# Second block: time steps beside the z columns, two PSUM banks for turned probabilities, taps split by tile, feed-forward products ahead of the taps

**Profiler page.** The page is one execution under the profiler, slowest core; times in us unless marked ns, Lnnn a source line. Parts: engine busy times, 40 slices in busy tenths (PEclk is TensorE's granted clock), DMA queues, the critical chain, the costliest instruction groups (busy, mean ns, idle before and its releaser), DMA issues.

```text
span 2577.9 us, 33803 instructions
## 1 busy us (share of the span) xinstructions
PE 2379.3 (92%) x13080; PEld 1980.6 (77%) x13080; DVE 1779.2 (69%) x2739; ACT 1298.3 (50%) x2066; POOL 987.1 (38%) x632
## 2 busy tenths in 40 slices
PE   6989989999998889999988999999999889999998
PEld 5777767887877667777876767798778767677987
DVE  4677659964777669967677566677475775666783
ACT  5445554444455454445545455565455454555653
POOL 1342256631432445534433354233344333532332
PEclk9999999999999999999999999999999999999999
DMA  5245459973344459864533325455545332254553
GB/s 184 82 123 155 134 169 340 330 234 107 105 130 143 154 196 310 295 211 148 172 100 97 100 84 164 141 163 166 172 151 169 105 93 97 82 164 139 163 168 134
DMA packets 260543, 410.89 MB, mean 159 GB/s; under 512 B 12704, under 2 KB 135840, under 8 KB 260256
## 3 DMA queue, kind: packets, MB, share of 16 engines
q1 hardware_dynamic: 245952, 355.78, 44.3%
q0 software_dynamic: 14432, 52.96, 5.8%
HBM read 407.65 MB, written 1.05 MB: 159 GB/s over the span
## 4 chain that ended last, share of the span: by engine, by line
PE 50%; DVE 30%; ACT 11%; issue 6%; POOL 1%; DMA 1%; DVEq 0%; SPq 0%; ACTq 0%
PE bank L626 49%; DVE arena L1745 7%; DVE w_lo L1719 7%; ACT w_hi L1164 5%; DVE tmp L1745 3%; DVE tmp L1737 2%; DVE prob L1745 2%; DVE arena L1737 2%; ACT prob L1167 1%; DVE probT L1745 1%; PE bank L698 1%; ACT arena L1166 1%; ACT L1166 1%; DVE prob L2348 1%; POOL w_lo L2500 1%
## 5 line engine op out<-in xcount | busy, mean ns | idle before, releaser
L626 PE MATMUL bank<-w_hi,arena_r 128*128 128x512 f32 (+1 forms) x3584 | 1154.9, 397 | 56.8 <-ACT arena L1166 17.2
L2500 POOL TENSOR_TENSOR w_lo<-raw,w_hi 128x1024 fp32r<-128x1024 f32 (+1 forms) x240 | 594.0, 2475 | 919.9 <-ACT w_hi L1164 919.5
L1164 ACT ACTIVATE w_hi<-raw 128x1024 fp32r<-128x1024 f32 (+1 forms) x672 | 695.8, 1050 | 488.7 <-PE bank L626 476.5
L1719 DVE TENSOR_TENSOR w_lo<-raw,w_hi 128x1024 fp32r<-128x1024 f32 x432 | 610.8, 1422 | 455.3 <-ACT w_hi L1164 444.5
L626 PEld LDWEIGHTS bank<-w_hi,arena_r 128*128 128x128 f32 x3584 | 680.0, 191 | 219.7 <-DVE w_lo L1719 27.1
L626 PE MATMUL bank<-arena_r,w_hi 128*128 128x256 f32 x3648 | 682.8, 289 | 19.9 <-POOL w_lo L2500 10.6
L626 PE MATMUL bank<-w_lo,arena_r 128*128 128x512 f32 (+1 forms) x1792 | 700.2, 391 | 0.0
L626 PEld LDWEIGHTS bank<-arena_r,w_hi 128*128 128x128 f32 x3648 | 577.3, 194 | 44.6 <-issue 24.5
L626 PE MATMUL bank<-arena_r,w_lo 128*128 128x256 f32 x1824 | 519.7, 285 | 0.0
L626 PEld LDWEIGHTS bank<-w_lo,arena_r 128*128 128x128 f32 x1792 | 342.5, 191 | 65.2 <-issue 0.5
L626 PEld LDWEIGHTS bank<-arena_r,w_lo 128*128 128x128 f32 x1824 | 353.9, 194 | 0.0
(11 more groups left out here) (195 smaller groups left out, 2310.3 us busy)
## 6 DMA issues: line engine op xcount, KB each, us to landing
raw<-in_w_in SPq DMA_DIRECT2D x284, 512.0 KB, 3.7
raw<-in_w_up SPq DMA_DIRECT2D x132, 512.0 KB, 4.6
arena<-in_w_ada POOLq DMA_DIRECT2D x96, 512.0 KB, 6.3
raw<-in_w_down SPq DMA_DIRECT2D x88, 512.0 KB, 4.7
raw<-in_w_gate SPq DMA_DIRECT2D x44, 512.0 KB, 5.4
raw<-in_w_out SPq DMA_DIRECT2D x32, 512.0 KB, 4.2
raw<-in_w_so SPq DMA_DIRECT2D x32, 512.0 KB, 4.3
raw<-in_w_ro SPq DMA_DIRECT2D x16, 512.0 KB, 4.8
```

The lines of the kernel that those rows point to most:

```text
L626: return e.matmul(out, lhsT, rhs, start=start, stop=stop, skip_group_check=skip)
L1164: return e.activation(out, in_, func, scale=scale)
L1719: e.tensor_tensor(w_lo[u % SPLIT][:, 0:n * width], raw[u % RAW][:, 0:n * width], h.bitcast(F32), ALU.subtract).then_inc(*up("lo_by_vector" ...
L2500: e.tensor_tensor(w_lo[u % SPLIT][:, 0:n * width], raw[u % RAW][:, 0:n * width], h.bitcast(F32), ALU.subtract).then_inc(*up("lo_by_gpsimd" ...
```

**Starting point.**

| | us |
|---|---|
| median of 3 runs | 2569.14 (2569.04 to 2576.24) |
| profiled execution, own time | 2579.7 |
| its span | 2577.9 |
| TensorE busy | 2379.3 (92%) |
| VectorE busy | 1779.2 (69%) |
| ScalarE busy | 1298.3 (50%) |
| GpSimd busy | 987.1 (38%) |
| granted TensorE clock, mean | 0.976 |

**Reference program.**

```python
proj = h @ w_in[l]
q, k, v, iq, ik, iw, z, xbc, dt_raw, ga, gm = jnp.split(proj, SPLIT_POINTS, axis=-1)
o_attn = dsa_attention(q, k, v, iq, ik, iw, n_keep) @ w_attn_o[l]      # 16 heads of 64
xbc = jax.nn.silu(causal_dwconv(xbc, ssm_conv_w[l], ssm_conv_b[l]))    # 4 taps, 3072 channels
dt = jax.nn.softplus(dt_raw.astype(jnp.float32) + dt_bias[l].astype(jnp.float32))
a_dt = (dt * a_cont).reshape(...)
y = ssd_scan(xs * dt_g, a_dt, bm, cm)                                  # needs cumsum(a_dt)
y = y * jax.nn.silu(z)
...
u = causal_dwconv(h @ w_up[l], ffn_conv_w[l], ffn_conv_b[l])           # 3 taps, 5632 channels
val, gate = jnp.split(u, 2, axis=-1)
x = x + g2 * ((jax.nn.silu(gate) * val) @ w_down[l])
```

**Patch.** Four things change. The time steps, but for their first step, are woven into the z columns that end before the scan (`z_a`), and no longer into attention; the silu of xbc is woven there too. The turned probabilities alternate between banks 5 and 7, so turning waits for the copy of two heads before; the turned time steps, also in bank 7, wait for the last of these copies. The six taps of a pair of xbc tiles are issued in two halves: those of the second tile come after the next unit's low part. In the feed-forward, the product of the tile before stands in front of the gate's taps and not behind them.

```diff
-        weave(stage("attention", l), (filler, 0.8), (steps, 0.4))
+        some(steps, 1)
+        weave(stage("attention", l), (filler, 0.8))
+        run(filler)
+        silu = stage("xbc_silu", l)
+        weave(stage("linear", l, "z_a"), (silu, 0.5), (steps, 1.5))
+        run(silu)
         run(steps)
-        run(filler)
-        z = stage("linear", l, "z_a")
-        silu = stage("xbc_silu", l)
-        for _ in range(3):
-            next(silu, None)
-            some(z, 2)
-        run(silu)
-        run(z)
...
-                        q.wait_ge(*(at("attention probT", l, h - 1) if h else at("bank read", last_in_5[l])))
+                        q.wait_ge(*(at("attention probT", l, h - 2) if h > 1 else (at("bank read", last_in_5[l]), at("head copied", l, 7))[h]))
...
-                                    done = e.transpose(banks[5][:, kt, t * P:(t + 1) * P],
+                                    done = e.transpose(banks[5 + 2 * (h % 2)][:, kt, t * P:(t + 1) * P],
...
-                q.wait_ge(*at("head copied", l, 7))
+                q.wait_ge(*at("attention probT", l, AH - 1))
...
-                        act(pt[:, 0, :], banks[5][:, 0, :], ACT.Copy)
-                        act(pt[:, 1, P:S], banks[5][:, 1, P:S], ACT.Copy).then_inc(
+                        act(pt[:, 0, :], banks[5 + 2 * (h % 2)][:, 0, :], ACT.Copy)
+                        act(pt[:, 1, P:S], banks[5 + 2 * (h % 2)][:, 1, P:S], ACT.Copy).then_inc(
...
+                late = None
                 for step in groups(l, name, name in ("conv_a", "dt", "xbc_a", "xbc_b")):
                     if step is None:
+                        if late is not None:
+                            late = xbc_taps(l, *late)
                         yield
                         continue
...
-                        t = tmp[4 + n % 2]
                         q.wait_ge(*at("xbc raw", l, n))
-                        for j in range(2):
-                            y = xbc[:, 2 * n + j, :]
-                            q.wait_ge(*(at("bank read", g) if j else at("xbc first tap", l, 2 * n)))
-                            for tap in (2, 1, 0):
-                                s = 3 - tap
-                                stt("ve_sink", ("xbc taps", l, n), y[:, s:S], t[:, j, 0:S - s],
-                                    v2(l, "conv_w", tap * 24 + 2 * n + j), y[:, s:S], ALU.mult, ALU.add)
-                                mine("ve_sink")
+                        q.wait_ge(*at("xbc first tap", l, 2 * n))
+                        xbc_taps(l, n, 0)
+                        q.wait_ge(*at("bank read", g))
+                        late = n, 1
+                if late is not None:
+                    xbc_taps(l, *late)
+
+            def xbc_taps(l, n, j):
+
+                y, t = xbc[:, 2 * n + j, :], tmp[4 + n % 2]
+                for tap in (2, 1, 0):
+                    s = 3 - tap
+                    stt("ve_sink", ("xbc taps", l, n) if j else ("xbc taps of the first", l, n), y[:, s:S], t[:, j, 0:S - s],
+                        v2(l, "conv_w", tap * 24 + 2 * n + j), y[:, s:S], ALU.mult, ALU.add)
+                    mine("ve_sink")
...
             def chunk_scores(l):
+                mine("ve_steps")
...
+                            if half == "gate2" and i:
+                                product(l, i - 1)
                             q.wait_ge(*at("fconv raw", l, n))
                             for j in range(2):
...
-                            if half == "gate2" and i:
-                                product(l, i - 1)
```

**After the run.** Faster: a run takes 1.2% less time than it did.

The kernel takes 2538.78 us (median of 6 runs, 2535.3 to 2550.28) against 2569.84 us before (now over 6 runs), a ratio of 0.9876 with a 95% interval of 0.9853 to 0.9898: about 31 us less. The profiled execution, the slowest of the six, spans 2548.1 us, where the one of before spanned 2577.9.

The account below looks back on a forecast made before the run. TensorE, nearly full, was taken to idle on weight splits queued in VectorE and ScalarE. Terms: 2 layers x (7 + 3 + 1 - 1 + 3) = 26 us at best, about 19 expected: 2550 us, range 2533 to 2565.

Parts of the forecast that it names:

- the time steps: Attention: about 22 small VectorE operations leave its queue for the z columns, counted as 3 us of 9 a layer.
- the split taps: Attention: three taps now follow the weight split, bringing it some 1.2 us earlier in 12 groups; half counted, 7 us a layer.
- the feed-forward's term: Up-projection: ScalarE's 42.3 us wait for products behind the taps goes, but TensorE idles only 7.1 us; 3 us a layer.
- the overlap between waits: Whole kernel: since waits overlap, about 19 us expected of the 26 us at best.
- the second bank: Attention: ends 11.8 us of turning waiting for the copy, but the next product waits for it too; 1 us a layer.
- late running sums: Behind attention: late sums may hold up TensorE's turning of the time steps, costing about 1 us a layer.
- the strongest way to a slower kernel: Before the scan: late time sums make TensorE wait 5 to 8 us a layer, giving 2579 us; chance of slower overall 0.06.

**Why the direction was right and the shares were wrong.**

**The main cause.** The kernel became 31 us faster, 2569.84 to 2538.78 us, and most of that is the feed-forward's product put in front of the taps: alone it took the up-projection of each layer from 149 to 138 us and the kernel to 0.9891 of its time. The smaller part is the time steps taken out of attention: alone they shortened attention from 130.3 to 119.7 us a layer, of which the next stretch gave back 3.7 to 4.8 us, and the kernel came to 0.9972. That second part is plain in the stages and in the run where it stands alone. On top of the first it does not show in the whole times: two kernels with the product early and the steps left in attention took 0.9891 and 0.9893 of the time before, two with the steps moved as well 0.9885 and 0.9876, and all four intervals overlap. The part of the program ahead of attention, which no edit touches, varied from 1280.6 to 1292.3 us between the profiled executions, as much as the steps are worth. The second PSUM bank and the split taps gained nothing that these runs show.

**The forecast as a whole.** The forecast was 2550 us, in a range of 2533 to 2565, and 2538.78 us lies in it. The gain of 31 us is more than the 19 us expected and more than the 26 us that the terms gave at best, mainly since the feed-forward's term, 3 us a layer, was far too small. Nothing showed of the overlap between waits for which the prediction took 7 us off: the stages add up to 35 us and the profiled spans differ by 30.

**Feed-forward: right mechanism, size wrong by almost four times.** The prediction saw that ScalarE stood 4.2 us a tile behind a product that VectorE made only after the gate's taps, but counted 3 us a layer, because TensorE showed only 7.1 us idle in 124 and the taps still preceded VectorE's low parts. The stage gained 11.1 us in layer 0. ScalarE's list in the kernel before, three gate tiles (start us, length, operation; in brackets the idle time ahead of it):

```profile
1732.28 0.63 ACT L1164 ACTIVATE arena_r<-tmp 128x512 fp32r<-128x512 f32 x1 [4.36 <-DVE tmp L1737]
1732.82 1.99 ACT L1164 ACTIVATE w_hi<-raw 128x1024 fp32r<-128x1024 f32 x2
...
1744.59 0.63 ACT L1164 ACTIVATE arena_r<-tmp 128x512 fp32r<-128x512 f32 x1 [4.48 <-DVE tmp L1737]
1745.13 1.99 ACT L1164 ACTIVATE w_hi<-raw 128x1024 fp32r<-128x1024 f32 x2
...
1757.95 0.63 ACT L1164 ACTIVATE arena_r<-tmp 128x512 fp32r<-128x512 f32 x1 [4.29 <-DVE tmp L1737]
1758.49 1.99 ACT L1164 ACTIVATE w_hi<-raw 128x1024 fp32r<-128x1024 f32 x2
```

and after:

```profile
1737.44 0.63 ACT L1161 ACTIVATE arena_r<-tmp 128x512 fp32r<-128x512 f32 x1 [0.16 <-DVE tmp L1734]
1737.98 1.99 ACT L1161 ACTIVATE w_hi<-raw 128x1024 fp32r<-128x1024 f32 x2
...
1749.63 0.63 ACT L1161 ACTIVATE arena_r<-tmp 128x512 fp32r<-128x512 f32 x1 [0.83 <-DVE tmp L1734]
1750.17 1.99 ACT L1161 ACTIVATE w_hi<-raw 128x1024 fp32r<-128x1024 f32 x2
...
1760.74 0.63 ACT L1161 ACTIVATE arena_r<-tmp 128x512 fp32r<-128x512 f32 x1 [0.42 <-DVE tmp L1734]
1761.28 1.99 ACT L1161 ACTIVATE w_hi<-raw 128x1024 fp32r<-128x1024 f32 x2
```

Behind the rounding of the product stand two high parts of weights, without which neither VectorE nor GpSimd can make the low parts of those units. Before, a pair of tiles took 12.31 and 13.36 us (1732.28 to 1744.59 to 1757.95); after, 12.19 and 11.11, with a mean of 11.65. A pair of tiles is four units of 24 matmuls, and after, a matmul of 256 columns starts each 0.12 us (three of them from 1739.89 to 1740.25 us): 4 x 24 x 0.12 = 11.5 us. So the stage is now at TensorE's pace. That ScalarE's queue was the cause, and not VectorE's, is shown by the run in which the product stayed behind the taps on VectorE and only its rounding on ScalarE, with GpSimd's low part of it, came half a tile later: the stage took 139.4 us, 10 of the 11 us less. The point that the taps precede the low parts was true and did not matter once ScalarE was ahead.

The other half of the error was to read TensorE's idle time as the bound on the gain. In the whole stage before, matmuls were busy 139.3 of 149.4 us, 10.1 us idle; weight loads were busy 135.7, 13.7 us idle. The gain of 11.1 us is more than the one and less than the other. A record of one matmul lasts 0.28 us here and the next one starts 0.12 us on, so the record reaches over the start of each pause. The prediction took 7.1 us from a stretch that left out 25 us of the stage, and then less than half of it. The Trainium skill, "Perfetto Trace Analysis", section "Identifying the Most-Contended Engine", says that matmul busy time is a poor measure of the distance to the roofline and names two others instead, one of them the busy share of weight loads. This trace agrees: that share went from 135.7 of 149.4 (91%) to 135.2 of 138.3 us (98%), and matmuls read 93% before.

**Attention: the sum right by luck, the terms wrong.** The prediction gave the split taps 7 us a layer, the time steps 3, and the second bank 1, together 11. Measured, the steps gave 10.5 and the others nothing, so two errors cancelled: with the taps together again attention took 119.7 us, with the steps back in it and everything else as after 130.4 and 130.8 us. The step that failed was to count a reordering as time: three taps moved behind the low part bring that low part forward, but VectorE still does every tap before the next head's mask, and the head's loop through mask, exponential, scaling and turning comes round no earlier (this is argued from the order of the list; what was run is that the split gains nothing). The 7 us also rest on a misread row. The 2.5 us that the prediction took for a run of taps, at 2011.32 us in the chain of before, is a single tap. Such a tap takes 0.48 us in the median of 71, and this one overlapped a weight split of GpSimd (three plain taps take some 1.5 us, so the 1.2 us by which the prediction moved the weight split forward came out close all the same):

```profile
2011.12 2.41 POOL L2500 TENSOR_TENSOR w_lo<-raw,w_hi 128x1024 fp32r<-128x1024 f32 x1 [2.59 <-ACT w_hi L1164]
```

What shortens the loop is less work in VectorE's list. VectorE was busy 92.9 of 130.3 us before and 83.0 of 119.8 after: 9.9 us less work, 10.5 us less time. The reverse holds as well: 24 idle operations added to attention made VectorE busy 8.1 us more and attention 7.1 us longer, though they waited for no other engine and fed none. The prediction counted a third of the steps' length as gain, 3 us of 9, and gave no reason for the share. VectorE was busy only 71% of the stage, but the added operations lengthened the stage nearly by their own length, so its idle time there was no slack; that it is waiting within the same loop is argued, not shown.

The second bank did end the wait that the trace named, 11.8 us of turning held by the copy. But the output product behind it waits for the same copy, and with the bank in place and the steps back in attention the stage had its old length, while with one bank and the steps moved it took 119.7 us. This term was forecast small, and was nil.

**The time given back: named, and four times its forecast size.** The prediction took off 1 us a layer for late running sums that hold up TensorE's turning of the time steps, and named a wait of 5 to 8 us there as the strongest way to a slower kernel. The stretch behind attention grew by 3.7 us in layer 1 and 4.9 in layer 0. With the steps back in attention it took 30.2 and 30.0 us. TensorE after, at the end of the z columns of layer 1:

```profile
2127.22 0.28 PE L623 MATMUL bank<-arena_r,w_lo 128*128 128x256 f32 x1
2129.53 0.24 PE L1081 MATMUL bank<-con,side 32*128 32x32 f32 x1 [2.03 <-DVE side L2386]
```

It stands idle for 2.03 us (2.78 in layer 0) until the running sum on VectorE is done, since the steps' work there, with the low parts between, takes 19 us from 2110.5 to 2129.5 us, and the z products are done at 2127.5. Behind the pause of layer 0 the granted clock fell: it read 0.50, its lower level (1.2 GHz), from 1436 to 1438 us, and 1.00 again from 1439. The 16 matmuls of the chunk scores took 4.55 us there, against 2.88 us with the steps back in attention, where TensorE made no such pause and the clock stayed at 1.00. Over the chunk scores and the turning of x together the clock averages 0.81, where it was 1.00 before, and the work takes 11.7 us instead of 9.7. So in layer 0 the pause cost 2.8 us and the clock behind it about 2.0. In layer 1 the clock stayed at 1.00 until 2138 us, and the same work took 10.1 us instead of 9.5.

**What to carry to other kernels.**

When an in-order engine waits for a result and the producers of another engine's input stand behind it, price the wait by what it holds up: move the waiting instruction half a period later, or its producer earlier, and see whether the stage comes to its next limit, as it did here (149.4 to 138.3 us, TensorE's pace). Reordering work inside an engine that is part of a loop may gain nothing, as the split taps did; taking work out of its list gained here about its length (9.9 us less work, 10.5 us less time), though that engine was busy only 71% of the stage. Before moving the work, look whether its new place has room for it with what runs on the neighbouring engines, and read TensorE's headroom from the weight loads as well as from the matmuls.

**What the runs showed of the hardware.**

Small VectorE operations took longer where they overlapped GpSimd's. In the z columns after the change, GpSimd splits weights while VectorE does the time steps; first GpSimd's rows, then VectorE's:

```profile
2117.65 2.55 POOL L2507 TENSOR_TENSOR w_lo<-raw,w_hi 128x1024 fp32r<-128x1024 f32 x1 [11.65 <-ACT w_hi L1161]
2126.43 2.50 POOL L2507 TENSOR_TENSOR w_lo<-raw,w_hi 128x1024 fp32r<-128x1024 f32 x1 [6.23 <-ACT w_hi L1161]
```

```profile
2117.96 2.38 DVE L1738 TENSOR_SCALAR tmp<-tmp 32x256 f32<-32x256 f32 x1
...
2120.83 0.28 DVE L1738 TENSOR_SCALAR tmp<-tmp 32x256 f32<-32x256 f32 x1
...
2126.74 2.73 DVE L2386 TENSOR_TENSOR_SCAN side<-con,tmp 32x256 f32<-32x256 f32 x1
```

An operation of 0.28 us took 2.38 us and ended 0.14 us after GpSimd's; the running sum took 2.73 us, and 0.68 us where no GpSimd work overlapped it (in the run with the steps back in attention). Those 2.05 us are as long as TensorE's pause of 2.03 us before the turned steps. The Trainium skill, "SBUF — State Buffer", section "Who interferes with whom", says that VectorE and GpSimd share one pair of ports as an exclusive lock, which VectorE needs for a two-port mode, as `tensor_scalar` can have, or for two inputs from SBUF beside a GpSimd instruction that reads it, and that whichever comes second is blocked. This trace agrees in these rows; that the pause would vanish without GpSimd's split there was not tried.
